# Level products of a chunked linear attention: 64 keys at the level of 64 tokens, two products of 32 keys at the level of 32

## The edit

At the level of 64 the product takes 64 columns of the stationary operand (keys 0 to 63) and not 128, its result has 64 partitions, and the predicated copy reads those 64. At the level of 32 one product of 128 keys by 64 queries becomes two, of 32 keys by 32 queries each: keys 0 to 31 go to partitions 0 to 31 of PSUM, and keys 64 to 95 to partitions 64 to 95. Its copy becomes two copies for each bank, of 32 partitions by 4 x 32 elements. The other levels stay as they are. There are 32 products at the level of 64; the 32 at the level of 32 become 64.

```diff
--- before.py
+++ after.py
@@ -721,13 +721,22 @@
 
                 blk = lambda ap, u, c, s: ap[:, (u * kc + c) * T + s * P:(u * kc + c) * T + s * P + P]
                 w = 64 if e.L else P
+
+                keys = 64 if e.L == 64 else P
                 pos = 0
                 for u in range(nu):
                     for s in range(2):
                         bk, o = banks[pos // 4], (pos % 4) * w
                         for c in range(kc):
                             r = blk(rhs, u, c, s)
-                            t = mm(PS[:, bk, o:o + w], blk(lhs, u, c, s), late(r, e.L) if e.L else r,
+                            if e.L == 32:
+
+
+                                for n in range(0, P, 64):
+                                    t = mm(PS[n:n + 32, bk, o + n // 2:o + n // 2 + 32], blk(lhs, u, c, s)[:, n:n + 32],
+                                           r[:, n + 32:n + 64], pos % 4 == 0 and c == 0, c == kc - 1)
+                                continue
+                            t = mm(PS[0:keys, bk, o:o + w], blk(lhs, u, c, s)[:, 0:keys], late(r, e.L) if e.L else r,
                                    pos % 4 == 0 and c == 0, c == kc - 1)
                         if pos % 4 == 3:
                             t.then_inc(s_lv_m[x], 1)
@@ -1695,17 +1704,27 @@
                         g.tensor_copy(cross, PS[:, banks[0], 0:nu * P]).then_inc(s_lv_v[x], 1)
                         continue
                     mi = 1 + LEVELS.index(L) if L else 0
+                    keys = 64 if L == 64 else P
+                    if L == 32:
+                        for n, bk in enumerate(banks):
+                            for m in range(0, P, 64):
+                                d = dst[m:m + 32, 512 * n:512 * n + 512].rearrange("p (r t) -> p r t", t=P)[:, :, m + 32:m + 64]
+                                src = PS[m:m + 32, bk, 0:256].rearrange("p (r t) -> p r t", t=64)[:, :, m // 2:m // 2 + 32]
+                                mask = MASK[m:m + 32, mi:mi + 1, m + 32:m + 64].broadcast_to([32, 4, 32])
+                                t = g.copy_predicated(d, mask, src)
+                            t.then_inc(s_lv_v[x], 1)
+                        continue
                     for n, bk in enumerate(banks):
-                        d = dst[:, 512 * n:512 * n + 512]
+                        d = dst[0:keys, 512 * n:512 * n + 512]
                         if L:
                             d = d.rearrange("p (r n t) -> p r n t", n=P // (2 * L), t=2 * L)[:, :, :, L:2 * L]
-                            src = PS[:, bk, 0:256].rearrange("p (r n t) -> p r n t", r=4, t=L)
-                            mask = late(MASK[:, mi, :], L).unsqueeze(1)
+                            src = PS[0:keys, bk, 0:256].rearrange("p (r n t) -> p r n t", r=4, t=L)
+                            mask = late(MASK[0:keys, mi, :], L).unsqueeze(1)
                         else:
                             d = d.rearrange("p (r t) -> p r t", t=P)
                             src = PS[:, bk, :].rearrange("p (r t) -> p r t", t=P)
                             mask = MASK[:, mi:mi + 1, :]
-                        g.copy_predicated(d, mask.broadcast_to([P] + list(d.shape[1:])), src).then_inc(s_lv_v[x], 1)
+                        g.copy_predicated(d, mask.broadcast_to([keys] + list(d.shape[1:])), src).then_inc(s_lv_v[x], 1)
 
             def head_norm_task(n):
                 O, junk = head_rows(n)
```

## The computation

```python
b = cumsum(log_f, axis=2)                       # per channel c
diff = b[:, :, :, None, :] - b[:, :, None, :, :]
decay = exp(where(causal[:, :, None], diff, -inf))
attn = einsum('bhtc,bhsc,bhtsc->bhts', q, k, decay)
```

## Where the time went without the edit

| what | value |
| --- | --- |
| median of 3 runs (lowest to highest) | 2828.65 us (2828.48 to 2829.17) |
| the profiled execution, its time | 2828.44 us |
| its span | 2826.6 us |
| mean granted TensorE clock | 0.999 |
| PE busy | 2801.9 us, 99% |
| PEld (weight loads) busy | 2421.4 us, 86% |
| DVE busy | 1763.4 us, 62% |
| ACT busy | 1391.2 us, 49% |
| DMA | 186 GB/s in the mean |

### One profiled run, no edit

The page is one execution under the profiler, slowest core; times in us unless marked ns, Lnnn a source line. Parts: engine busy times, 40 slices in busy tenths (PEclk is TensorE's granted clock), DMA queues, the critical chain, the costliest instruction groups (busy, mean ns, idle before and its releaser), DMA issues.

```text
span 2826.6 us, 37146 instructions
## 1 busy us (share of the span) xinstructions
PE 2801.9 (99%) x15158; PEld 2421.4 (86%) x15158; DVE 1763.4 (62%) x2003; ACT 1391.2 (49%) x1700; POOL 65.2 (2%) x55
## 2 busy tenths in 40 slices
PE   8999999999999999999999999999999999999998
PEld 7888888888888888888898988888888888888887
DVE  6778865575645655567678745566566645665556
ACT  6555454664444443445546544454454444443443
POOL 0000000100000000000001000000000000000000
PEclk9999999999999999999999999999999999999999
DMA  9555455556565566665655565665656666556654
GB/s 325 180 166 166 137 180 179 173 180 199 187 197 183 185 201 194 188 191 172 192 162 149 162 196 159 192 197 183 199 182 189 193 196 189 183 187 203 191 189 158
DMA packets 432779, 525.22 MB, mean 186 GB/s; under 512 B 18096, under 2 KB 346208, under 8 KB 431968
## 3 DMA queue, kind: packets, MB, share of 16 engines
q1 hardware_dynamic: 430880, 514.71, 58.7%
q0 software_dynamic: 1440, 7.88, 0.7%
q10 hardware_dynamic: 288, 0.24, 0.0%
HBM read 520.66 MB, written 2.11 MB: 185 GB/s over the span
## 4 chain that ended last, share of the span: by engine, by line
PE 97%; DVE 1%; ACT 0%; issue 0%; DMA 0%; POOL 0%; DVEq 0%; POOLq 0%; ACTq 0%
PE PS L496 97%; DVE X L1466 1%; PE PS L499 0%; DVE AR L1460 0%; DVE A_HL L1466 0%; DVE RL L1460 0%; DMA GC<-in_gains 0%; ACT SP L983 0%; POOL ST L2121 0%; DVE AR L1661 0%; ACT RH L983 0%; DVE AR L1463 0%; ACT A_HL L983 0%; DVE B_HL L1466 0%; ACT AR L983 0%
## 5 line engine op out<-in xcount | busy, mean ns | idle before, releaser
L1460 DVE TENSOR_TENSOR RL<-RAW,RH 128x1024 fp32r<-128x1024 f32 x954 | 1156.5, 1224 | 789.9 <-ACT RH L983 788.4
L983 ACT ACTIVATE RH<-RAW 128x1024 fp32r<-128x1024 f32 (+1 forms) x961 | 1004.5, 1057 | 840.7 <-PE PS L496 807.8
L496 PE MATMUL PS<-A_HL,RH 128*128 128x512 f32 x3272 | 790.0, 392 | 10.4 <-ACT RH L983 7.7
L496 PEld LDWEIGHTS PS<-A_HL,RH 128*128 128x128 f32 x3272 | 601.1, 189 | 128.5 <-issue 8.9
L496 PE MATMUL PS<-RH,A_HL 128*128 128x512 f32 x1728 | 537.8, 390 | 0.0
L496 PE MATMUL PS<-B_HL,RH 128*128 128x512 f32 x1856 | 444.4, 391 | 0.9 <-DVE B_HL L1466 0.9
L496 PEld LDWEIGHTS PS<-A_HL,RL 128*128 128x128 f32 x3272 | 422.2, 191 | 18.5 <-issue 1.1
L496 PE MATMUL PS<-A_HL,RL 128*128 128x256 f32 x3272 | 434.7, 284 | 0.0
L496 PEld LDWEIGHTS PS<-B_HL,RH 128*128 128x128 f32 x1856 | 340.9, 188 | 67.1 <-DVE B_HL L1466 1.1
L496 PEld LDWEIGHTS PS<-RH,A_HL 128*128 128x128 f32 x1728 | 324.4, 188 | 67.3 <-issue 0.2
L496 PE MATMUL PS<-RL,A_HL 128*128 128x512 f32 x864 | 336.2, 389 | 0.0
(11 more groups left out here) (112 smaller groups left out, 922.7 us busy)
## 6 DMA issues: line engine op xcount, KB each, us to landing
RAW<-in_w_in SPq DMA_DIRECT2D x288, 512.0 KB, 3.9
RAW<-in_w_ffn_in SPq DMA_DIRECT2D x176, 512.0 KB, 4.5
RAW<-in_w_ffn_out SPq DMA_DIRECT2D x88, 512.0 KB, 4.7
RAW<-in_w_ffn_gate SPq DMA_DIRECT2D x88, 512.0 KB, 4.4
RAW<-in_w_ffn_up SPq DMA_DIRECT2D x88, 512.0 KB, 4.4
RAW<-in_w_ffn_down SPq DMA_DIRECT2D x88, 512.0 KB, 4.8
RAW<-in_w_out SPq DMA_DIRECT2D x64, 512.0 KB, 4.7
RAW<-in_w_branch_b SPq DMA_DIRECT2D x32, 512.0 KB, 4.6
```

What stands on the lines that cost most here:

```text
L496: return g.matmul(o, l, r, start=start, stop=stop, skip_group_check=True)
L983: return g.activation(o, i, f, bias=bias, scale=scale, accum_out=accum)
L1460: return g.tensor_tensor(o, a, b, f)
```

## Measured

The kernel needs nearly the same time, 0.15% less.

| kernel | median us (runs) | lowest to highest |
| --- | --- | --- |
| before, measured beside it | 2828.58 (21) | 2827.91 to 2830.00 |
| with the change | 2824.37 (21) | 2824.03 to 2825.15 |

The ratio is 0.9985, with a 95% interval of 0.9979 to 0.9991: 4.2 us faster, 0.15%. The profiled execution of the change has a span of 2822.6 us, against 2826.6 before; the granted TensorE clock is 0.999 in both. PE is busy for 2796.0 us, 5.9 less than before, so 1.9 us more of the span than before are idle.

A forecast was written before the change was run, and what follows sets the result against it. The prediction took TensorE to bound the kernel where the change acts. Savings of 3.3 us (level of 64) and 1.7 (level of 32), less 0.8 for eight bursts, summed to 4.2 us: 2824.5 us, range 2821.5 to 2829.5.

The forecast's parts named there:

- TensorE bounds the kernel there, and a saving on it can reach the end: Between 260 and 385 us PE is busy 124.44 of 125 us; what TensorE saves there should reach the end.
- The pace of a record is set by the load of its columns: In wide bursts, loading 128 columns sets the pace, 106 to 117 ns a record; fewer columns shorten the load.
- 65 ns for a record at the level of 64: 64 records at the level of 64 fall from 117 ns to about 65 with half the columns: 3.3 us saved.
- 45 ns for a record at the level of 32: At the level of 32, 128 records at 45 ns, 5.8 us, replace 64 taking 7.5 us: 1.7 us saved.
- 0.1 us for entering and leaving a burst: Eight bursts change the array's use on entry and exit, costing 0.1 us each, 0.8 us in all.
- strongest way to a slower kernel: Narrow loads don't lower a record's floor: 128 records cost 117 ns each, time 2836.2 us; over 0.2% slower had chance 0.08.
- VectorE gets more but smaller copies, which its idle time covers: Four bursts' worth of extra, smaller copies fit VectorE's idle time, as it is busy 98.04 of 125 us.

## Afterwards

### Why the prediction was right in its number and wrong in three of its steps

The change made the kernel 4.2 us faster (2824.37 against 2828.58 us, ratio 0.9985, interval 0.9979 to 0.9991), because a narrow product holds TensorE, which bounds the kernel, for less time: by the starts in the traces the changed bursts give back 6.1 us of its stream, and 2.1 of them are lost to new waits for VectorE. A burst is the 8 products of one level that follow each other, 16 records in the trace, or 32 at the level of 32 with the change; the lead is the time by which TensorE is at a product earlier than in the kernel before. The forecast was 2824.5 us. Its sum was 3.3 us for the level of 64, 1.7 for the level of 32, less 0.8 for entering and leaving eight bursts. Measured are 2.1 us for the level of 64, 4.0 for the level of 32, both with the cost of entry in them, less 2.1 in waits that it had not seen. Terms that were off in opposite ways met in the sum: that the number came out so near is luck.

**TensorE bounds the kernel there, and a saving on it can reach the end: held in part.** In the second block every 0.5 or 1.0 us that a burst saved was kept, 3.1 us in all. In the first block 3.0 us were saved and 0.95 was left.

**The pace of a record is set by the load of its columns: held for the wide record.** Two float32 records stand for one product, and with 128 stationary and 64 moving columns the prediction took the load for the limit, at 106 to 117 ns. With the stationary columns cut to 64 and the moving ones left at 64, a record fell from 106 ns to 67. A load of 128 columns lasts 191 ns, one of 64 138 ns and one of 32 112 ns: 53 ns for 64 columns and 26 for 32. By the Trainium skill (TensorE: Matmul & The Clock Gate, "LDWEIGHTS (loading the stationary operand)") a load costs its columns divided by 1.2 in ns, whatever its rows, which makes 53 and 27 ns of those differences: the traces agree. The whole of a load they have longer, 191 ns for 128 columns where that rule gives 107; it is the pace of the wide burst's records, 106 ns, that comes near it. What sets the 67 ns of the narrower record no run here shows.

**65 ns for a record at the level of 64: held, but what it is set against was mis-sized.** The narrow burst of 16 records takes 1.08 us, so 67 ns each. The prediction took the difference to 117 ns, the busy time of the whole group over its count; but the stream was held for 1.70 us by such a burst before, 106 ns a record, a number that it had given too. The saving is then 0.62 us; less the later start of a narrow burst (0.09) this leaves 0.53 us for each of the four bursts and not the forecast's 0.83 less 0.1, and the kernel with the level of 64 alone ran 2.16 us under before.

**45 ns for a record at the level of 32: mis-sized.** It was 19 ns, 0.62 us for a burst of 32 records where 16 wide ones had held 1.70, and the burst saves 0.99 us where the prediction had some 0.4 before the cost of entry. With both products in the same quarter of the array's columns, and of the PSUM partitions that go with them, a record took 35 ns and the kernel 0.9 us more (2825.29 us), so about half of the price of a record is gone because neighbours in two quarters overlap. The Trainium skill (TensorEngine Tiling (Array Packing), "Key Properties") has it that different tiles can load weights and multiply at the same time; 19 against 35 ns bears it out here.

**0.1 us for entering and leaving a burst: held.** A narrow burst at the level of 32 starts 0.32 us after the start of the full product ahead of it, and the wide one before started 0.23 us after, so 0.09 us. The prediction's strongest way to a slower kernel, a record that stays at 117 ns when it is narrow, fell with the 67 and 19 ns.

**"VectorE gets more but smaller copies, which its idle time covers": this step failed.** It took VectorE's idle time over 125 us (98.04 busy) for a reserve at the place that counts. A split copy of 32 x 128 elements lasts 290 to 294 ns, where the wide one it halves took some 436; four take 1.24 us for two banks and not 0.78. In the ten microseconds between a level-32 burst of the first block and the factors that VectorE multiplies for the next burst it has no idle time (291.64 to 301.95 us of the kernel before): before, the factors ended 0.88 us ahead of TensorE's start, and 0.15 us is the least that lies between the two, so 0.73 us was slack. The burst brings TensorE there 0.99 us sooner against VectorE's work, and the copies take 0.60 us more to the next start (1.27 and not 0.67): 0.99 + 0.60 - 0.73 = 0.86 us short, where the lead fell by 0.94, as the burst that had waited also held the stream for 0.07 us longer. Neither would have cost as much by itself: by this sum the earlier arrival alone leaves 0.26 us, and the longer copies alone, 0.60 us, would fit into the slack, which no run tries. With the wide copies put back the kernel took 2823.35 us, 1.0 under the change, and the lead fell by 0.31 there. With next to no copy at that level, and most of its pairs so left out of the result, it took 2822.80, and the new waits were gone. So the split of the copies has 1.0 of the 2.1 us by the medians (1.35 by the leads in the traces), and TensorE's earlier arrival the rest. The Trainium skill's remark (TensorEngine Tiling (Array Packing), "PSUM Bottleneck"), that tiling speeds up TensorE but not the reading of PSUM, is borne out by this.

**The two levels together.** Before the level of 32 was tried without the level of 64 I had expected that VectorE's pace would cut any lead back to one value, so that the level of 32 alone would end the first block as far ahead as the whole change. It ran 1.74 us under before and not 3.0. VectorE waits ahead of that burst for ScalarE, and ScalarE for TensorE, so its work follows an earlier lead, and behind the burst the same is lost whatever lead TensorE brings: 1.36 us over the next two bursts, where the burst had saved 0.99. Alone, the level of 32 gains nothing in the first block (its lead there ends at -0.07 us) and 1.9 us in the second.

### What to carry to other kernels

Where the load of the stationary operand sets the pace of a matmul, cut its columns to those that count, and try independent small products in different column quarters. But count the instructions that read the results: one masked copy over all partitions was cheaper here than two over the parts that were written. And ask for the slack of the other engine between the place of the saving and the next hand-over, not for its busy share over the stage.

### What the runs showed of the hardware that I had not expected

- Float32 records with 32 stationary and 32 moving columns, alternating between two column quarters, pass at 19 ns each; in one quarter at 35 ns. All use the full 128 rows, so the overlap doesn't need different rows. The PSUM partitions change with the quarter, so the runs don't tell which of the two makes it.
- A predicated copy out of PSUM lasted 142 ns for 2 elements a partition, 290 for 128 and 430 for 256, and as long on 64 partitions (428 to 432 ns) as on 128 (436 at the median). Leaving partitions out gained nothing; about 140 ns of an instruction don't depend on its elements, an estimate from the 142 ns for 2 of them.
- A burst that had waited for its factors started some 0.15 us after VectorE's last write in three kernels (302.07 and 302.22 with the change; 301.66 and 301.81 with the wide copies; 302.80 and 302.94 with the level of 32 alone), and then held the stream 0.07 us longer, 1.78 us and not 1.70.
